# Gate chunks first in the projection, state weights made on GpSimd, x modulated in four parts

## The edit

- Block order in the setup is 0, 4, 1, 5, 2, 6, 3, 7 (shift and scale of the same quarter of x after each other). After each pair VectorE modulates the four tiles of that quarter (`tiles`), into temporaries that lie where the gates come later.
- x is loaded ahead of B and C and turned in two parts, after blocks 1 (4) and 2 (1); B and C are turned after the fourth block. VectorE takes these pieces in at steps 20, 40, 60, 74 and 84 of its parameter chain. log_dt is loaded ahead of x, B and C.
- The first two chunks of w_in are loaded before the last w_ada block; buffers are laid out anew so that this memory is free.
- The projection begins with the gate chunks. V is made on GpSimd, one batch per gate pass, and flipped by TensorE after the pass's third chunk; ScalarE copies and stores it there, GpSimd makes P in the same pass.
- In attention SP issues `vnew` after K page 2 instead of after K page 0, and the V pages two each at pages 2 to 5.

```diff
-    PROJ, GATES, GLU = 0, 4 * KA, 4 * KA + 2 * KD
+    GATES, PROJ, GLU = 0, 2 * KD, 4 * KA + 2 * KD
@@ SP, setup
-            with sp.Fori(0, 2 * UNITS) as i:
-                for u in range(UNITS):
-                    load_unit(i * UNITS + u, u, i, u)
+            with sp.Fori(0, UNITS - 1) as i:
+                for half in range(2):
+                    load_block(i * 2 + half, i + half * UNITS)
+            load_block(2 * UNITS - 2, UNITS - 1)
+            load_proj(0, 0, column(0))
+            load_proj(1, 1, column(1))
+            load_block(2 * UNITS - 1, 2 * UNITS - 1)
@@ SP, attention
-                values = ((0,), (1,), (2, 3), (4,), (5,), (6, 7), (), ())
+                values = ((), (), (0, 1), (2, 3), (4, 5), (6, 7), (), ())
-                    if back and p == 0:
+                    if back and p == KSLOTS - 1:
                         sp.wait_ge(S["pv_rows"], j + 1)
@@ GpSimd
+            def state_weights(i):
+                pool.wait_ge(S["w_flipped"], i + 1)
+                for z, power, rows in ((V, revs[0], bb1), (VT, revs[1], bb2)):
+                    own.mark(g.tensor_tensor(blocks(z), ..., ALU.mult))
+                own.settle()
+                g.tensor_tensor(V[:], V[:], VT[:], ALU.add).then_inc(S["v_ready"], 1)
+                pool.wait_ge(S["v_ready"], i + 1)
+            state_weights(0)
+            out_of_state(0, first=True)
+            with pool.Fori(1, BATCHES) as i:
+                own.begin(i, 5, first=1)
+                store_gates(i - 1)
+                state_weights(i)
+                out_of_state(i)
+                own.end(BATCHES - 1)
+            store_gates(BATCHES - 1)
@@ TensorE
+            ada_block(0)
+            turn(setup[1:4], {0: lambda: pe.wait_ge(S["params_landed"], 9 * 16), 2: lambda: pe.wait_ge(S["ssm_landed"], 5 * 16)})
+            ada_block(1)
+            turn(setup[12:20], {0: lambda: pe.wait_ge(S["x_landed"], 32)})
+            ada_block(2)
+            turn(setup[20:28])
+            ada_block(3)
+            turn(setup[4:12], {0: lambda: pe.wait_ge(S["ssm_landed"], 11 * 16)})
+            for n in range(4, 2 * UNITS):
+                ada_block(n)
+            def proj_pass(i, gates):
                 for m in range(4):
                     ada_unit(m, i * 16 + (UNITS1 // RING * 16 + 16), i + 2 * UNITS, m)
                     product(...)
+                    if gates and m == 2:
+                        state_weights(i)
@@ ScalarE
+            act.dma_start(log_dt[:], ...); act.dma_start(xrows[:, 0:2, :], ...); act.dma_start(xrows[0:SB * ST, 2, :], ...)
+            act.wait_ge(S["ssm_landed"], 5 * 16)
             for v, (b, c) in enumerate(...):    # B and C
@@ VectorE
+            def tiles(q):
+                first = q * (KD // UNITS)
+                dve.wait_ge(S["ada_mod"], 2 * q + 3)
+                dve.wait_ge(S["flips_read"], flips[0])
+                own.step(v.tensor_scalar(mod[:, SC1 + first:...], mod[:, SC1 + first:...], 1.0, None, ADD))
+                for k in range(first, first + KD // UNITS):
+                    modulate(k, SH1, SC1, hH, hL, S["h_ready"], modulated[k % 2][:])
+            def with_block(n):
+                block(n)
+                if n == 1: read_turns(setup[12:20])
+                if n == 2: read_turns(setup[20:28]); tiles(0)
+                if n == 3: read_turns(setup[4:12]); ...; tiles(1)
+                if n == 5: tiles(2)
+            pieces = {20: 1, 40: 2, 60: 3, 74: 4, 84: 5}
...
+            block(6)
+            block(7)
+            tiles(3)
```

More of the change, by code:

```diff
@@ L652, in out_of_state, with store_gates @@
                 own.mark(g.tensor_tensor(blocks(PT), power(pows[0]), rows(c1), ALU.mult))
[L653 removed]
                 if not first:
                     pool.wait_ge(S["p_stored"], i * 16)
[L656 to L666 removed]
+                own.step(g.tensor_tensor(blocks(PX), power(pows[1]), rows(c2), ALU.mult))
+                own.step(g.tensor_tensor(PX[:], PT[:], PX[:], ALU.add))
+                pool.dma_start(p_d[ds(i, 1)].rearrange("o p c -> (o p) c"), PX[:].rearrange("p g m -> p (g m)")).then_inc(S["p_stored"], 16)
+            def store_gates(i):
                 for m in range(4):
@@ L875, in ada_turn, with ada_block @@
                 last.then_inc(S["ada_turned"], 1)
+            def ada_block(n):
+                for u in range(UNITS):
+                    ada_unit(u, n * 16 + 16, n, u)
+                ada_turn(n)
             pe.wait_ge(S["c_ready"], 1)
-            for u in range(UNITS):
-                ada_unit(u, 16, 0, u)
-            ada_turn(0)
-            turn(setup[1:12], {0: lambda: pe.wait_ge(S["params_landed"], 9 * 16), 2: lambda: pe.wait_ge(S["ssm_landed"], 11 * 16)})
-            with pe.Fori(1, UNITS) as i:
-                for u in range(UNITS):
-                    ada_unit(u, i * 16 + 16, i, u)
-                ada_turn(i)
@@ new lines, in _, with state_weights @@
+            turn(setup[1:4], {0: lambda: pe.wait_ge(S["params_landed"], 9 * 16), 2: lambda: pe.wait_ge(S["ssm_landed"], 5 * 16)})
[7 more added lines that the diff above has]
+                ada_block(n)
+            def state_weights(b):
+                pe.wait_ge(S["v_ready"], b + 1)
+                pe.wait_ge(S["w_read"], b + 1)
+                for gg in range(GB):
+                    t.transpose(bank[4 + gg // 4][:, (gg % 4) * P:(gg % 4 + 1) * P], V[:, gg, :], ident[:])
+                for gg in range(GB):
+                    last = t.matmul(bank[6][:, gg * GC:(gg + 1) * GC], V[:, gg, :],
+                                    c1[:, ds(b * GB + gg, 1), :].rearrange("p o n -> p (o n)"), start=True, stop=True)
+                last.then_inc(S["w_flipped"], 1)
@@ L1271, in proj_pass @@
                         split_proj(i * 4 + (m + 2), m % 2, i * 32 + (m // 2 + 1) * 16 + 16)
-            with act.Fori(0, GATES // 4) as i:
+                    if gates and m == 2:
+                        state_weights(i, first)
+            proj_pass(GATES // 4, True, first=True)
+            with act.Fori(GATES // 4 + 1, PROJ // 4) as i:
+                proj_pass(i, True)
+            for name in ("w1_stored", "taps_stored", "p_stored"):
+                act.wait_ge(S[name], 16 * BATCHES)
+            with act.Fori(PROJ // 4, GLU // 4 - 1) as i:
                 proj_pass(i, False)
-            proj_pass(GATES // 4, True, first=True)
-            with act.Fori(GATES // 4 + 1, GLU // 4 - 1) as i:
-                proj_pass(i, True)
-            proj_pass(GLU // 4 - 1, True, last=True)
+            proj_pass(GLU // 4 - 1, False, last=True)
             act.wait_ge(S["flips_read"], 4 + 8 + KD + 18)
@@ L1500, in step @@
                 own.mark(ins)
+                own.settle()
                 steps[0] += 1
[L1502 to L1504 removed]
+                if steps[0] in pieces:
+                    with_block(pieces.pop(steps[0]))
             def s64(n):
```

220 lines of the change are left out of this document (88 added, 132 removed).

## The program it belongs to

```python
mod = silu(c) @ w_ada + b_ada                 # 2048 x 12288: sh1, sc1, g1, sh2, sc2, g2
h = x * (1.0 + sc1) + sh1
q, k, v, u, ga, gb = split(h @ w_in)          # 2048 x 8192; ga, gb are the gates
att = stick_breaking(q, k_all, v_all)         # samples read 8 pages of K and V each
y_s = gelu(s5(u, ...)); y_s = y_s * sigmoid(y_s @ w_glu + b_glu)
merged = sigmoid(ga) * (att @ w_att_br) + sigmoid(gb) * (y_s @ w_ssm_br)
x = LN(alpha * x + (1 + g1) * (merged @ w_out))
x = LN(alpha * x + (1 + g2) * conv_ffn(x * (1 + sc2) + sh2))
```

## Where the time went without the edit

| | us |
|---|---|
| median of 3 runs (2565.45 to 2575.57) | 2572.51 |
| profiled execution | 2574.98 |
| its span | 2573.3 |
| TensorE matmuls busy | 2234.5 (87%) |
| VectorE busy | 1224.6 (48%) |
| ScalarE busy | 740.6 (29%) |
| GpSimd busy | 235.4 (9%) |

### One profiled run, no edit

One profiled execution on the slowest core, in us unless ns is written; L12 is line 12 of the kernel. 1 busy time (PEld: TensorE's weight loads), 2 busy tenths in 40 slices (PEclk: granted clock), 3 DMA queues, 4 the chain that ended last, 5 costly groups with the idle time before them and its releaser, 6 DMA issues.

```text
span 2573.3 us, 43107 instructions
## 1 busy us (share of the span) xinstructions
PE 2234.5 (87%) x15405; PEld 2013.6 (78%) x15405; DVE 1224.6 (48%) x1815; ACT 740.6 (29%) x945; POOL 235.4 (9%) x564
## 2 busy tenths in 40 slices
PE   4575999999996777654599997999999999999996
PEld 2254888888885555444499995999999999999995
DVE  3655222222224333353366457665466546546665
ACT  0011222322222333201233224442333233323323
POOL 0450000000001110101000002010011001001102
PEclk9567999999998898756799997999999999999999
DMA  8576887888857666423467651544654465365441
GB/s 280 193 264 194 251 248 246 257 266 267 273 167 269 254 245 238 149 67 100 133 173 212 166 155 38 152 140 135 167 152 135 135 171 148 105 177 148 133 125 54
DMA packets 585902, 462.02 MB, mean 180 GB/s; under 512 B 16978, under 2 KB 511538, under 8 KB 585506
## 3 DMA queue, kind: packets, MB, share of 16 engines
q1 hardware_dynamic: 574539, 436.68, 55.6%
q0 software_dynamic: 4672, 15.44, 1.7%
q10 hardware_dynamic: 6624, 9.02, 1.1%
HBM read 437.51 MB, written 23.58 MB: 179 GB/s over the span
## 4 chain that ended last, share of the span: by engine, by line
PE 78%; DVE 9%; DMA 5%; issue 3%; SPq 2%; ACT 1%; ACTq 1%; POOL 1%; DVEq 0%; POOLq 0%
PE bank L912 21%; PE bank L913 21%; PE bank L914 21%; PE bank L865 3%; DMA kpage<-in_cache_k 2%; PE bank L1011 1%; PE bank L1082 1%; PE bank L839 1%; PE bank L961 1%; PE bank L898 1%; DMA log_dt<-in_ssm_log_dt 1%; DMA ring<-in_w_ada 1%; PE bank L946 1%; PE bank L1142 1%; SPq L484 1%
## 5 line engine op out<-in xcount | busy, mean ns | idle before, releaser
L912 PE MATMUL bank<-hH,wH 128*128 128x320 f32 x2432 | 764.8, 314 | 46.0 <-DVE wL L1478 27.6
L914 PE MATMUL bank<-hH,wL 128*128 128x320 f32 x2432 | 755.3, 311 | 0.0
L913 PE MATMUL bank<-hL,wH 128*128 128x320 f32 x2432 | 755.3, 311 | 0.0
L912 PEld LDWEIGHTS bank<-hH,wH 128*128 128x128 f32 x2432 | 459.6, 189 | 106.2 <-issue 95.6
L1473 DVE TENSOR_TENSOR wL<-ring,wH 128x2048 fp32r<-128x2048 f32 (+3 forms) x208 | 391.5, 1882 | 266.7 <-ACT wH L1190 266.7
L913 PEld LDWEIGHTS bank<-hL,wH 128*128 128x128 f32 x2432 | 460.5, 189 | 0.0
L914 PEld LDWEIGHTS bank<-hH,wL 128*128 128x128 f32 x2432 | 460.1, 189 | 0.0
L1190 ACT ACTIVATE wH<-ring 128x2048 fp32r<-128x2048 f32 (+3 forms) x208 | 330.0, 1586 | 383.6 <-PE bank L914 378.9
L1478 DVE TENSOR_TENSOR wL<-pring,wH 128x2048 fp32r<-128x2048 f32 x64 | 146.6, 2292 | 382.7 <-ACT wH L1195 382.7
L912 PE MATMUL bank<-fH,wH 128*128 128x320 f32 x704 | 220.0, 313 | 11.3 <-DVE fL L1979 11.3
L913 PE MATMUL bank<-fL,wH 128*128 128x320 f32 x704 | 219.3, 312 | 0.0
(11 more groups left out here) (384 smaller groups left out, 2784.8 us busy)
## 6 DMA issues: line engine op xcount, KB each, us to landing
ring<-in_w_ada SPq DMA_DIRECT2D x96, 1024.0 KB, 9.4
ring<-in_w_up SPq DMA_DIRECT2D x88, 1024.0 KB, 5.8
pring<-in_w_in SPq DMA_DIRECT2D x64, 1024.0 KB, 7.6
kpage<-in_cache_k SPq DMA_DIRECT2D x64, 512.0 KB, 5.6
vpage<-in_cache_v SPq DMA_DIRECT2D x64, 512.0 KB, 5.9
ring<-in_w_down SPq DMA_DIRECT2D x32, 768.0 KB, 5.0
ring<-in_w_down SPq DMA_DIRECT2D x32, 640.0 KB, 4.5
ring<-in_w_out SPq DMA_DIRECT2D x16, 1024.0 KB, 6.0
```

Source lines behind the costliest of these rows:

```text
L912: t.matmul(acc, a[:, k, :], high[:, k, :], start=(k == 0), stop=False)
L913: t.matmul(acc, a[:, k, :], low[:, k, :], start=False, stop=False)
L914: last = t.matmul(acc, b[:, k, :], high[:, k, :], start=False, stop=(k == K - 1))
```

## Timing with the edit

New time over old: 0.9736, so faster.

The changed kernel takes 2504.05 us, the median of four runs (2499.29 to 2507.43), beside 2572.6 for the kernel before in four runs of the same comparison. The ratio is 0.9736, 95% interval 0.9711 to 0.9762: 68 us or 2.6% less. The forecast was 2490 us, 83 us less, with a range of 2468 to 2520. The mechanism held: most of the 14 us that are missing were missed in the setup.

A forecast was written before the change was run, and what follows sets the result against it. Setup bound by a VectorE chain, projection by TensorE. Setup -86.6, projection +22.6, its end -4.2, attention -15 sum to -83.2: 2490 us against the median 2572.51, range 2468 to 2520.

The forecast's parts named there:

- The start of the chain: Setup: VectorE's first parameter step at 40 us (between 36 and 50) instead of 50.04, first ada row copy at 34 to 38.
- The chain: Setup, VectorE after its first step: 37 us own work, 15 x copies, 7 B and C turns, 20 tiles, 5 waits.
- The end of the setup: VectorE's chain ends at 124 us, above the loads' 110, so VectorE sets it; projection starts at 143 instead of 229.6.
- GpSimd's holding: Setup's tail: the last four tiles run beside GpSimd's six operations and lose 8 us, between 0 and 12.
- The projection: Eight gate passes take on the state weights' transposes and small matmuls on TensorE: +22.6 us, feeding them hidden.
- the eight times 2.8: Projection: 2.8 us of added TensorE transposes and small matmuls in each of eight gate passes, given as +22.6 us.
- Rival (d): Slower than before: TensorE waits for V in each gate pass; 2597 us if GpSimd's loop takes 50 us; chance 0.02.
- (b): GpSimd holds VectorE's splits through a whole batch in the gate passes: 70 us, total 2560; chance 0.05.
- Rival (a): Setup interleaving fails: chain starts at 50, block turns waited for as now (12.8 us), attention gives nothing; 2527 us; chance 0.12.
- The projection's end: After the projection, turn copies no longer wait for the last gate store: -4.2 us.
- Attention: K page 1 comes about 2.1 us earlier per sample, times 7: -15 us, between 0 and -27.
- a later page may give some back: Attention loop: a K page after page 1 may lose part of the 2.1 us gained per sample; no size given.

## Looking back

### Why the prediction was right and where it was wrong

**Direction and mechanism: right.** The setup was a VectorE chain, taking V out of it and the tiles into its gaps shortens it, and the projection pays for the flips.

**The start of the chain: mis-sized by 6.7 us.** Forecast 40, measured 46.65, inside the bounds of 36 to 50. The step that failed is "so the copy stays at about 34 to 38". It looked at ScalarE's queue alone. The copy also needs block 0, whose last unit moved from 26.46 to 38.26 with x, B and C loaded beside it: 5.4 us of that stay when B and C are taken away and x is left, the other 6.4 go with B and C. (No run moved x by itself.) The queue added the last 2 us. I had also taken the 7.58 us of log_dt's issue for its own; the same issue took 0.77 us ahead of B and C, and the bias behind them 8.29 instead of 1.50.

**The chain: 87.9 us instead of 84.** The twelve tiles took 19.9 us where I said 20, the copies of x 12 instead of 14.7, but the waits for the turns of blocks 4 and 1 took 9.64 and 2.06, 11.7 us where I had put 5.

**The end of the setup: the step that failed.** The sentence "124 us, above the 110 of the loads, so VectorE sets it" compared VectorE's chain with loads that run freely, at a unit in 2.72 us throughout. They don't. First, the loads had other company: from 20 to 30 us, beside B, C and the rest of x, the DMA engines were fully busy and moved 235 GB/s; from 80 to 90 us, with w_ada alone, they moved 385 (busy time by stretch; the last three columns are clock, DMA share, GB/s):

```profile
20.00:30.00 10.00, 0.65 (x4) 0.20 (x8) 0.00 (x0) 0.00 (x0) 0.00 (x0) 1.00 1.03 235
...
80.00:90.00 10.00, 8.16 (x65) 5.13 (x64) 8.99 (x34) 0.60 (x1) 0.00 (x0) 0.79 1.05 385
```

Second, the ring has four slots: between 60 and 140 us SP waited 52.4 us in 17 times for TensorE to free one. TensorE spent 19.6 us of that stretch on the flips of x, B and C and stood 2.41 us more until VectorE had read a bank of them; from 90 to 100 us the DMA engines were busy to 0.40. Third, "the two first w_in chunks move ahead of block 7, into landing time that VectorE's chain covers" is the step of the text that put 2 MB and 8.11 us of issue in front of the last block, with no cover left: VectorE idled 12.48 us. The run with w_in behind block 7 confirms the third point: the wait falls to 5.46 us. The run with the tiles last says the same from the other side, a shorter chain without an earlier block 7. How much of the 12.48 us each of the first two holds I did not separate.

**GpSimd's holding: a right term, in the wrong kernel.** I priced it at 8 (0 to 12). In the changed kernel it is 0, because the last block's delay moved the tiles behind GpSimd's work. That is luck: the start, the chain and the wait for block 7 are together some 21 us over the forecast, and this term, come out at nothing, gives 8 of them back. In the run with w_in behind block 7 it is 5.9 (12.5 instead of 6.6 us), and with GpSimd told to wait it is gone. The Trainium skill (GPSIMD Engine Reference, 8. Key points) says that GpSimd shares its SBUF interfaces with VectorE and contends with its two-input operations and its two-port modes. The rows agree for the first kind: a two-input operation of 0.22 us took 1.95 us. A one-input scale-and-shift of 0.41 took 2.07; whether it runs in a two-port mode no row shows. The cast of the tile didn't meet GpSimd in any run read. By the rule alone I had put the start at 147, with all six operations beside the tiles; where tiles met GpSimd it was three of them and 5.6 to 5.9 us, so no run bears that sum out.

**The projection: 22.6 forecast, 27.8 measured.** Without the late units it is 560.0 to 562.0 us, 19.1 to 21.1 above that of before, near the eight times 2.8 (which is 22.4; the 22.6 was a small slip). The other 7 to 8 us are one wait per gate pass. The diff moves each unit behind two more w_in loads in SP's queue, and I priced that at nothing. The step that failed is "3.6 us of cover against the 3.8 by which the row at 142.91 is late. Nothing": I measured the held split against TensorE alone, its first reader. The split has a second one, SP, which waits for the buffer it frees, and behind that load stands the unit of w_ada. The holding itself came as forecast, 3.2 us; it was its path that I missed. A gate pass lasts 36.9 to 38.0 us instead of 36.6, and the longest stands on the bound of 38.

**Splits, V and the rivals.** As forecast: splits of up to 5.47 us in the gate passes alone, and no wait of TensorE for wL or V in them.
Rival (d) is out, and (b) as it was put: no wait for V, none for wL. But rival (b) was right that GpSimd's holding of a split reaches TensorE, by SP's queue and at a tenth of its price. Rival (a) is out too, as a whole: the tiles do interleave, and taking that away costs 17 us. Two of its parts came near: the chain's start (50, measured 46.65) and the waits for turns (12.8, measured 11.7).

**The projection's end: right.** The copy starts 0.9 us behind the flip and waits for no gate store, -3.9 against -4.2.

**Attention: the size right, in part by luck.** Over six samples the periods shrink from 34.5 to 32.4 us (835.74 to 1042.93 before, 786.02 to 980.59 after), 2.1 each as forecast. The third flip's wait was between 3.67 and 4.68 us before and is now between 1.08 and 1.21, less by 2.8 on average instead of the 2.1 I said, and in four of six samples it is ScalarE's copy that ends it. That "a later page may give some back" came true: the fifth flip waits 2.24 to 2.78 us, where it waited at most 1.05. Two views of that stretch, six samples, before and after (busy time, columns as in rows 1):

```profile
835.70:1042.90 207.20, 159.87 (x1645) 110.31 (x1644) 80.64 (x157) 77.34 (x114) 23.12 (x72) 0.87 0.65 242
```

```profile
786.00:980.60 194.60, 154.34 (x1648) 106.32 (x1647) 79.90 (x156) 77.92 (x114) 23.10 (x72) 0.87 0.69 259
```

TensorE's idle time falls from 47.3 to 40.3 us, 7.0 of the 12.6. The other 5.5 are busy time of the same matmuls, some of which run shorter right behind the shortened wait: the flips of z_rows, which follow the third K flip, take 0.60 us for four in the changed kernel's sample, 418 ns each on average before and 273 after. In that sample the granted clock from the third flip to the fourth is 1.00; in the sample of rows 9, behind the wait of 3.84 us, it is 0.58. This gain I had not counted, and by chance it made good what the later pages took back.

### What to carry to other kernels

Treat each queue's order as a resource of its own, and give every instruction that you expect to be late all its readers: the engine that uses its result, and the queue that waits for the buffer it frees, with what stands behind that wait. These two questions were worth 6 to 10 us in the projection and 7 us of VectorE's wait at the end of the setup. When a bound is taken away, don't compare the next engine with a load floor at the best rate: a ring ties the loads to the engine that frees it. And start a helper engine after the critical engine's operation, not beside it, if what the helper makes isn't wanted soon: one wait gave 5.6 us behind the last block of the setup (2.8 in the median, which lies within its interval) and 7 in the projection.

### What the runs showed of the hardware

- Beside GpSimd a short VectorE operation lasts about as long as the GpSimd operation: 0.41, 0.22 and 0.23 us became 2.07, 1.95 and 2.40, while GpSimd kept its 1.93, 1.98 and 2.35. Beside a long one they take turns: the split begun at 232.60 ends 2.16 us after GpSimd's product ends (235.91), about its own 2.29, and GpSimd's sum begun at 235.99 ends 2.26 us after that split (238.07), about its own 2.40. The Trainium skill (SBUF — State Buffer, SBUF: two separate sides) calls the shared pair of ports an exclusive lock held for a whole instruction; these rows look so.
- One issue can hold its engine for many microseconds, by what stands ahead of it in the queue: 6.68 to 8.29 us in ScalarE's queue among B and C (log_dt took 0.77 us ahead of them), and 8.11 us for two w_in chunks on SP behind seven units of w_ada (0.37 us for one in the projection).
- Fully busy DMA engines moved 235 GB/s from 20 to 30 us, with B and C among the loads, and 385 GB/s from 80 to 90 us, with w_ada alone.
